# One readout product for two heads, summed squares ahead of the mean product, and an earlier final scale

**Profile.** One profiled execution on the slowest core, in us unless ns is written; L12 is line 12 of the kernel. 1 busy time (PEld: TensorE's weight loads), 2 busy tenths in 40 slices (PEclk: granted clock), 3 DMA queues, 4 the chain that ended last, 5 costly groups with the idle time before them and its releaser, 6 DMA issues. The chain is left out here.

```text
span 476.8 us, 7844 instructions; the slowest of 8 cores (474.0 to 476.8 us)
## 1 busy us (share of the span) xinstructions
PE 454.8 (95%) x3146; PEld 426.6 (89%) x3146; DVE 315.4 (66%) x639; ACT 193.3 (41%) x328; POOL 56.6 (12%) x35
## 2 busy tenths in 40 slices
PE   0999999999999999999999999999989999999993
PEld 0997789999999999999999999998879899898892
DVE  2445627664555678659558478375999787696785
ACT  3566733341032322122114121126967738566812
POOL 1234200010110622202202030000000000000000
PEclk9999999999999999999999999999999999999999
DMA  7999769954842520211311202221322240630631
GB/s 207 319 291 323 245 180 269 302 168 192 274 117 79 170 63 34 89 45 44 91 43 46 89 7 83 90 92 32 127 85 61 84 144 1 197 125 10 217 98 45
DMA packets 19259, 61.74 MB, mean 129 GB/s; under 512 B 3608, under 2 KB 5016, under 8 KB 18712
## 3 DMA queue, kind: packets, MB, share of 16 engines
q1 hardware_dynamic: 19224, 61.24, 40.8%
HBM read 57.48 MB, written 3.76 MB: 128 GB/s over the span
## 5 line engine op out<-in xcount | busy, mean ns | idle before, releaser
L517 PE MATMUL bank<-xs,whi 128*128 128x344 f32 (+1 forms) x432 | 142.2, 329 | 0.0
L518 PE MATMUL bank<-xs,whi 128*128 128x344 f32 (+1 forms) x432 | 137.8, 319 | 0.0
L519 PE MATMUL bank<-xs,wlo 128*128 128x344 f32 (+1 forms) x432 | 137.6, 318 | 0.0
L517 PEld LDWEIGHTS bank<-xs,whi 128*128 128x128 f32 x432 | 81.2, 188 | 2.5 <-issue 0.7
L518 PEld LDWEIGHTS bank<-xs,whi 128*128 128x128 f32 x432 | 81.1, 188 | 0.7
L519 PEld LDWEIGHTS bank<-xs,wlo 128*128 128x128 f32 x432 | 81.3, 188 | 0.0
L535 PE MATMUL bank<-xo,wraw 128*128 128x132 f32 (+1 forms) x544 | 66.4, 278 | 0.0
L535 PEld LDWEIGHTS bank<-xo,wraw 128*128 128x128 f32 x544 | 63.7, 190 | 1.1 <-issue 0.8
L500 POOL TENSOR_TENSOR wlo<-wraw,whi 128x1024 fp32r<-128x1024 f32 x18 | 44.2, 2457 | 125.1 <-ACT whi L807 124.5
L826 ACT ACTIVATE xpad<-bank 128x344 f32<-128x344 f32 x36 | 16.3, 453 | 74.1 <-PE bank L519 74.1
L1063 DVE SCALAR_TENSOR_TENSOR cy<-xpad,c_par,cy 128x1031 f32<-128x1031 f32 x30 | 43.5, 1450 | 1.1
(11 more groups left out here) (282 smaller groups left out, 722.6 us busy)
## 6 DMA issues: line engine op xcount, KB each, us to landing
wraw<-in_w_stream SPq DMA_DIRECT2D x92, 512.0 KB, 5.2
x_raw<-in_xT SPq DMA_DIRECT2D x8, 514.0 KB, 11.0
m_raw<-in_memT SPq DMA_DIRECT2D x2, 512.0 KB, 7.8
ck<-in_cache_k SPq DMA_DIRECT2D x1, 1024.0 KB, 9.0
cv<-in_cache_v SPq DMA_DIRECT2D x1, 1024.0 KB, 8.5
out_mem_kT<-kT SPq DMA_DIRECT2D x1, 1024.0 KB, 8.4
out_mem_v<-vm SPq DMA_DIRECT2D x1, 1024.0 KB, 10.1
w_rg<-in_w_rg SPq DMA_DIRECT2D x8, 128.0 KB, 5.5
```

Source lines behind the costliest of these rows:

```text
L517: mm(out, lh, rh, start=first, stop=False, skip_group_check=skip)
L518: mm(out, lh, rl, start=False, stop=False, skip_group_check=skip)
L519: return mm(out, ll, rh, start=False, stop=last, skip_group_check=skip)
```

**Old kernel.**

| | before |
|---|---|
| median of 3 executions | 480.26 us (478.05 to 543.09) |
| profiled execution, its own time | 478.62 us |
| span of its slowest core (core 2) | 476.8 us |
| TensorE (PE) busy | 454.8 us, 95%, 3146 instructions |
| weight loads (PEld) busy | 426.6 us, 89% |
| VectorE (DVE) busy | 315.4 us, 66%, 639 instructions |
| ScalarE (ACT) busy | 193.3 us, 41% |
| DMA, mean | 129 GB/s |

**Task.**

```python
y_diag = jnp.einsum('bcijg,bcijgh,bcjghp->bcighp', cb, decay, xs)
...
y_off = jnp.einsum('bcign,bcghpn,bcigh->bcighp', cc, h_in, jnp.exp(acum))
y = (y_diag + y_off).reshape(bsz, seqlen, SSD_HEADS, SSD_HEAD_DIM)
...
s_y = s_y + ssd_d.astype(f32)[:, None] * s_x
s_y = s_y.reshape(bsz, seqlen, D_SSD) * jax.nn.silu(ssd_z)
s_y = s_y.reshape(bsz, seqlen, SSD_GROUPS, D_SSD // SSD_GROUPS)
s_y = s_y * lax.rsqrt(jnp.mean(s_y * s_y, axis=-1, keepdims=True) + RMS_EPS)
ssd_out = s_y.reshape(bsz, seqlen, D_SSD) * ssd_norm_g.astype(f32)
...
mix = jnp.concatenate([rg_out, ssd_out, xa_out], axis=-1) @ w_out.astype(f32)
res = DEEPNORM_ALPHA * xf + mix
mu = jnp.mean(res, axis=-1, keepdims=True)
var = jnp.mean(jnp.square(res - mu), axis=-1, keepdims=True)
y = (res - mu) * lax.rsqrt(var + LN_EPS) * ln_g.astype(f32) + ln_b.astype(f32)
```

**Modification.** The part of YO within the chunk was, for each of the tile's two heads, one product over 128 columns and one over 4, with 64 channels as weights. It is now one product over 2 x 128 columns and one over 2 x 4, with all 128 channels as weights; each head's half of the rows is read from its own half of the columns, so VectorE adds it in two operations of 64 partitions. A new step QS sums the squares of four tiles on VectorE in two operations, and RMS multiplies that sum alone, where it accumulated four products; the first RMS and RMN come one tile later in the schedule. In LN, VectorE multiplies by the layer's scale before it waits for the standard deviation. ScalarE then shifts three tiles and VectorE five, where it was four and four, and the two stores are cut in the same way.

```diff
@@ -99,12 +99,12 @@
 
     for t in range(NT + 1):
         first, middle, end, copy = thirds("P", 3 + t) if t < NT - 1 else thirds("R", t - NT + 1)
-        s += [first] + ([("ST", t - 1)] if t else []) + [middle] + ([("S", 2 + t)] if t < NT else [])
+        s += [first] + ([("ST", t - 1)] if t else []) + ([("RMS", 0), ("RMN", 0)] if t == 5 else []) + [middle] + ([("S", 2 + t)] if t < NT else [])
         s += [("ZS", t - 1)] if t else []
         s += [("GS", 0), ("RH", 2), ("RH", 3), ("RW", 2), ("RW", 3)] if t == NT else []
         s += [end] + ([("YO", t - 1)] if t else []) + ([("Z", t), ("XT", t)] if t < NT else []) + [copy]
         s += [("SQ", t - 1)] if t else []
-        s += [("BC", t + 1)] if t < 3 else [("RMS", 0), ("RMN", 0)] if t == 4 else [("G", 0)] if t == 7 else []
+        s += [("BC", t + 1)] if t < 3 else [("QS", 0)] if t == 4 else [("G", 0)] if t == 7 else []
         s += [("CV", 3 + t)] if t < NT - 1 else [("RC0", 0), ("RC1", 0), ("RC2", 0)] if t == NT - 1 else []
     s += [("G", 1), ("GS", 1), ("RC0", 1), ("RC1", 1), ("GT", 0), ("GU", 0), ("GV", 0), ("FV", 0), ("FA", 0), ("RC2", 1),
           ("R", 2), ("RM", 2), ("FB", 0), ("RC0", 2), ("GT", 1), ("GU", 1), ("GV", 1), ("FV", 1), ("RL", 2), ("FA", 1), ("RC1", 2),
...
@@ -115,7 +115,7 @@
         if i < NT - 1:
             s += [("RMS", 1), ("RMN", 1)] if i == 4 else []
             s += [("FB", i - 1), ("RX", i), ("G", i), ("GS", i)] + ([("RH", i + 2)] if i + 2 < NT else [])
-            s += [("RC2", i)] + ([("RW", i + 2)] if i + 2 < NT else [])
+            s += [("RC2", i)] + ([("RW", i + 2)] if i + 2 < NT else []) + ([("QS", 1)] if i == 3 else [])
     s += [("RX", 7), ("RC2", 7), ("OS", 0), ("FB", 6), ("G", 7), ("GS", 7), ("GT", 7), ("GU", 7), ("GV", 7), ("FV", 7), ("OS", 1),
           ("OR", 6), ("FA", 7), ("RO", 0), ("OS", 2), ("OS", 3), ("FB", 7), ("OS", 4), ("OS", 5), ("SUM", 0), ("OS", 6), ("SUM", 1), ("OS", 7), ("OR", 7),
           ("LN", 0)]
...
@@ -471,9 +471,9 @@
             sp.wait_ge(last_set, NT)
             store(O["rg_edge"], r_edge[:])
             store(O["rg_last"], r_last[:])
-            for h in range(2):
+            for h, t in enumerate((slice(0, 3), slice(3, NT))):
                 sp.wait_ge(ln_y[h], 1)
-                sp.dma_start(O["y"][:, 4 * h:4 * h + 4, :], res[:, 4 * h:4 * h + 4, :]).then_inc(y_stored, 16)
+                sp.dma_start(O["y"][:, t, :], res[:, t, :]).then_inc(y_stored, 16)
             sp.wait_ge(stored, 16 * 7)
             sp.wait_ge(y_stored, 32)
 
...
@@ -762,18 +762,14 @@
                     pe.wait_ge(m_done, i // 2 + 2)
                     mm(o[:, 0:Q], h_in[:, i % 2, :], Cown[:, g, 0:Q], start=True, stop=True)
                     mm(o[:, Q:OT], h0[:, i * P:(i + 1) * P], Cown[:, g, Q:OT], start=True, stop=True)
-                    for hh in range(2):
-                        r = slice(HD * hh, HD * hh + HD)
-                        mm(o[r, 256:256 + Q], xs7[:, i % 2, r], M[:, 2 * i + hh, :], start=True, stop=True)
-                        last = mm(o[r, 256 + Q:256 + OT], xss[:, i % 2, r], Ms[:, 2 * i + hh, :], start=True, stop=True)
-                    give(last, "YO", i, 0)
+                    within = o[:, OT:3 * OT].rearrange("p (h t) -> p h t", h=2)
+                    mm(within[:, :, 0:Q], xs7[:, i % 2, :], M[:, 2 * i:2 * i + 2, :], start=True, stop=True)
+                    give(mm(within[:, :, Q:OT], xss[:, i % 2, :], Ms[:, 2 * i:2 * i + 2, :], start=True, stop=True), "YO", i, 0)
                 elif kind == "RMS":
 
                     o = take("RMS", i, 0)
-                    for t in range(4 * i, 4 * i + 4):
-                        pe.wait_ge(sq_done, t + 1)
-                        last = mm(o[:, 0:OT], mean_w[:], EA[:, t, :], start=t == 4 * i, stop=t == 4 * i + 3)
-                    give(last, "RMS", i, 0)
+                    pe.wait_ge(sq_sum, i + 1)
+                    give(mm(o[:, 0:OT], mean_w[:], EA[:, 4 * i, :], start=True, stop=True), "RMS", i, 0)
                 elif kind in GATE_PARTS:
 
                     pe.wait_ge(rg_conv, 3 * i + GATE_PARTS[kind] + 1)
...
@@ -1004,8 +1000,8 @@
                     act.wait_ge(*filled("LN", 0, 1))
                     fn(inv[:], bank[:, bank_of("LN", 0, 1), 0:OT], ACT.Sqrt, scale=1.0, bias=eps[:, 0:1]).then_inc(ln_std, 1)
                     act.wait_ge(ln_norm, 1)
-                    for t in range(4):
-                        last = fn(res[:, t, :], res[:, t, :], ACT.Identity, scale=lnp[:, t, 0:1], bias=lnp[:, t, 1:2])
+                    for t in range(3):
+                        last = fn(res[:, t, :], res[:, t, :], ACT.Identity, scale=1.0, bias=lnp[:, t, 1:2])
                     last.then_inc(ln_y[0], 1)
 
         @block.vector
...
@@ -1372,13 +1368,21 @@
                     dve.wait_ge(*emptied("EA", i // 3, 0))
                     k, y = bank_of("YO", i, 0), yt[:, i, :]
                     step(tt(y, EA[:, i, :], bank[:, k, 0:OT], ALU.mult))
-                    tt(y, y, bank[:, k, 256:256 + OT], ALU.add).then_inc(read[k], 1)
+                    own.did(tt(y[0:HD, :], y[0:HD, :], bank[0:HD, k, OT:2 * OT], ALU.add))
+                    tt(y[HD:P, :], y[HD:P, :], bank[HD:P, k, 2 * OT:3 * OT], ALU.add).then_inc(read[k], 1)
+                    own.settle()
                     dve.wait_ge(*emptied("YO", i, 0))
                     prompt, samples = own_tokens(cy[:, i % 2, :])
                     own.did(stt(y[:, 0:Q], prompt, chan[:, i, 0:1], y[:, 0:Q], ALU.mult, ALU.add))
                     step(stt(y[:, Q:OT], samples, chan[:, i, 0:1], y[:, Q:OT], ALU.mult, ALU.add))
                     dve.wait_ge(*emptied("Z", i, 0))
                     stt(y, y, 0.5, gate[:, i % 2, :], ALU.mult, ALU.mult).then_inc(y_done, 1)
+                elif kind == "QS":
+
+                    t = 4 * i
+                    dve.wait_ge(sq_done, t + 4)
+                    step(tt(EA[:, t:t + 2, :], EA[:, t:t + 2, :], EA[:, t + 2:t + 4, :], ALU.add))
+                    tt(EA[:, t, :], EA[:, t, :], EA[:, t + 1, :], ALU.add).then_inc(sq_sum, 1)
                 elif kind == "RMN":
 
                     dve.wait_ge(*emptied("RMS", i, 0))
...
@@ -1458,17 +1462,16 @@
                         step(tt(r, r, bank[:, k, 0:OT].unsqueeze(1).to_broadcast([P, t1 - t0, OT]), ALU.subtract))
                         dve.wait_ge(*((out_bank, bk + 1) if bk < 2 else (out_step, NT)))
                         tt(r, r, bank[:, bk, 0:(t1 - t0) * OT].rearrange("p (t i) -> p t i", i=OT), ALU.add).then_inc(ln_off, 1)
+                    for bk in range(3):
+                        t0, t1 = 3 * bk, min(3 * bk + 3, NT)
+                        dve.wait_ge(ln_sq, bk + 1)
+                        own.did(tt(res[:, t0:t1, :], res[:, t0:t1, :], lnp[:, t0:t1, 0:1].to_broadcast([P, t1 - t0, OT]), ALU.mult))
                     dve.wait_ge(ln_std, 1)
                     step(nc.vector.reciprocal(inv[:], inv[:]))
-                    dve.wait_ge(ln_off, 3)
-                    dve.wait_ge(ln_sq, 3)
-                    r = res[:, 0:4, :]
-                    tt(r, r, inv[:].unsqueeze(1).to_broadcast([P, 4, OT]), ALU.mult).then_inc(ln_norm, 1)
-                    for t in range(4, NT):
-                        own.did(stt(res[:, t, :], res[:, t, :], lnp[:, t, 0:1], inv[:], ALU.mult, ALU.mult))
-                    own.settle()
-                    r = res[:, 4:NT, :]
-                    tt(r, r, lnp[:, 4:NT, 1:2].to_broadcast([P, 4, OT]), ALU.add).then_inc(ln_y[1], 1)
+                    first, rest = res[:, 0:3, :], res[:, 3:NT, :]
+                    tt(first, first, inv[:].unsqueeze(1).to_broadcast([P, 3, OT]), ALU.mult).then_inc(ln_norm, 1)
+                    step(tt(rest, rest, inv[:].unsqueeze(1).to_broadcast([P, NT - 3, OT]), ALU.mult))
+                    tt(rest, rest, lnp[:, 3:NT, 1:2].to_broadcast([P, NT - 3, OT]), ALU.add).then_inc(ln_y[1], 1)
 
 
 OFFSETS = dict(rg_x=0, rg_gate=D, xbc=2 * D, z=2 * D + XBC * P, dt=3 * D + XBC * P, q=3 * D + XBC * P + NH)
```

More of the change, by code:

```diff
@@ L332, in hybrid_step @@
         seg_done, seg_exp, m_done = sem("seg_done"), sem("seg_exp"), sem("m_done")
-        y_done, sq_done = sem("y_done"), sem("sq_done")
+        y_done, sq_done, sq_sum = sem("y_done"), sem("sq_done"), sem("sq_sum")
         rg_par_dve, rg_par_act, rg_der = sem("rg_par_dve"), sem("rg_par_act"), sem("rg_der")
```

**After the run.** New time over old: 0.9915, so faster.

The changed kernel takes 474.25 us (median of 5 executions, 473.96 to 475.43). Its ratio to the kernel before is 0.9915, with a 95% interval of 0.9902 to 0.9928: about 4.1 us less, between 3.4 and 4.7 us. The ratio is taken over undisturbed executions, and by it the kernel before takes about 478.3 us.

What follows compares the result with a forecast made beforehand. TensorE was taken to bound the kernel where the change acts. Savings of 2.8 + 1.3 + 0.2 less 0.4 give 3.9 us, so 478 to 480 us becomes 475.2 us, between 472.8 and 477.6 us.

Steps and rivals of the forecast that it cites:

- TensorE's queue sets the time, and what leaves it leaves the end: In the stretch holding the readout TensorE is busy throughout, so time taken from its queue comes off the end.
- The readout saves 0.35 us a tile, 2.8 us: YO's block within the chunk goes from 1.14 us to an estimated 0.79 us, saving 2.8 us over eight tiles.
- What the readout's cost is made of: Old readout block: 0.22 us per 128-column full-weight product, 0.37 us per 64-wide one, so 0.15 us at the four-row change.
- Six of eight passes of the mean fall away, 1.3 us: RMS mean product: eight passes of about 0.11 us become two, saving 0.67 us twice, with the squares still ready in time.
- VectorE's additions cost 0.4 us: Split addition and sums of squares cost only where TensorE waits; 0.4 us charged for the second sum in 340 to 365 us.
- The tail gives 0.2 us: Final scale fits VectorE's idle time before the last reciprocal; behind it four operations become one wide one, about 0.2 us less.

**Why the prediction was right in its sum, and where its terms missed.**

The forecast was 475.2 us, and 474.25 us was measured (ratio 0.9915, 0.9902 to 0.9928), a drop of 4.1 us with 3.9 us forecast. The main cause is TensorE's shorter queue: the kernel is bound by that engine where the change acts, and the readout stage with the work behind it, up to the LayerNorm's mean product, fell from 271.9 to 268.2 us, by 3.7 us. The time from the last reciprocal to the end fell from 6.7 to 5.95 us. Term by term:

- **TensorE's queue sets the time, and what leaves it leaves the end.** Held. With only the wide readout product the stages shrank by 2.3 us, with only the sum of squares and its one-product mean by 1.2 us, with only the new tail by 0.8 us; together they give 4.3 us, and the whole change shows 4.4 us. Nothing came back as a new wait of TensorE.
- **The readout saves 0.35 us a tile, 2.8 us.** The measured saving is 0.28 us a tile, 2.3 us by the stages. The wide product was sized well (0.61 us, with 0.59 us expected). The small product behind it was mis-sized: 0.20 us was taken over from the old 64-wide one, and 0.32 us was measured. Ahead of the wide product 0.07 us fell away, which was not foreseen and gave part of it back.
- **What the readout's cost is made of.** The forecast saw a cost at each change to the 4-row product, and that is there. It took for granted that the two heads' columns pass one after the other in any form. They need not: with the four old products merely reordered, both 128-row ones first, the block of products within the chunk fell from 1.14 to 0.58 us and the kernel took 474.23 us, as much gain as the whole change. With the same order but both heads written to the same 64 rows (which leaves the other rows without this part of the result) the block took 0.90 us. So two neighbouring products of 64 weights on different halves run at the same time, the old order kept them apart, and one product of 256 columns (0.93 us for the block) gives this up. The Trainium skill, page "TensorEngine Tiling (Array Packing)", section "Key Properties", says that different tiles of the array work in parallel and that changing the tiling mode drains the engine; these runs agree, with half the busy time for the reordered products (3.5 instead of 6.9 us) and 0.15 us at the change of rows.
- **Six of eight passes of the mean fall away, 1.3 us.** Held: with only this part changed 0.68 us fell away in the readouts' stage and 0.56 us behind it. A pass takes 0.11 us from one start to the next; the 1.06 us that the trace before shows for eight counts the last one to its modelled end.
- **VectorE's additions cost 0.4 us.** They cost nothing that shows. The second sum was placed in the stretch of 340 to 365 us, where VectorE is busy 92%; in the trace after it runs at 371 us, and TensorE is idle in that stretch for the same 1.5 us as before. The added 0.3 us a tile falls into time in which VectorE had waited for the readout.
- **The tail gives 0.2 us.** It gave 0.8 us, the most mis-sized term. VectorE's arithmetic behind the reciprocal was counted (it gave 0.3 us, from 3.53 to 3.22 us), the ends of the two stores were not. Before, ScalarE's half and VectorE's half were ready within 0.11 us, and from VectorE's last operation 3.2 us passed until the end; with three and five tiles the first store leaves 0.6 us ahead of the second, and 2.7 us pass (medians of the cores). With the early scale but four and four tiles the tail took 6.4 us, against 6.85 us for a kernel with the old tail on the same chip: about half of the gain is the arithmetic and half the cut.

That the sum of 3.9 us was close is in part luck: the readout's shortfall of 0.5 us and the tail's surplus of 0.6 us cancel, and the charge for VectorE fell away.

**What to carry to other kernels.**

Before products are merged into a wider one, see whether two narrow ones on different halves of the output rows can stand next to each other: here their order alone was worth 4.1 us, and of the 0.56 us that it saved a tile 0.32 us came from the two halves at one time. Put products with the same number of weight rows in a row: grouping them so gave the other 0.24 us. At the end of a kernel, let the first of two stores be ready early: here that took about 0.5 us off the time behind the last operation.

**What the runs showed that was not expected.**

- Two 64-wide products of 128 columns took 0.37 us together on different halves, as long as one alone, and 0.58 us on the same half. The Trainium skill, page "TensorE: Matmul & The Clock Gate", section "What picks the tile position", says that the output's start partition decides the column tile; the run with both heads on rows 0 to 63 agrees, in 0.58 against 0.37 us.
- TensorE's load of 4 rows x 128 weights took 182 ns, that of 4 x 64 weights 130 ns (medians). The two passes of the wide small product took 0.32 us, which is as much as four narrow passes on one half. That the loads set this is argued from the rows, not shown.
- The first sum of squares took VectorE 1.80 us and the second 0.73 us, though both add the same shapes: its wide operation took 1.50 us instead of 0.43 us, with GpSimd busy for 1.2 us beside the first and idle beside the second. That GpSimd is the cause was not tested; TensorE waited for neither.
- ScalarE's shift of one tile took 482 ns with a scale and a bias for each partition, and 389 ns where the scale is a constant. The Trainium skill, page "ScalarE: Activation LUTs", section "What ACT_TABLE_LOAD costs", gives about 93 ns for each such operand; the trace agrees, with 93 ns.
- The latest core began its first readout at 191.7 us in the trace before and at 194.1 us in that with only the wide readout product, although nothing ahead of it was changed; a single execution hides a gain of this size.
